# Two copies of the normed activations by token instead of three, and a seventh buffer for rows of the u table

### What is the reference?

```python
h = rmsnorm(x, norm2) * (1 + sc2) + sh2          # normed activations, by token
eidx, gates = ...                                # 8 heads x 16 picks for each token
a = einsum('td,thkd->thk', h, u_tab[eidx])       # a row of u (1024 floats) for every pick
coef = gates * gelu(a)
y = einsum('thk,thkd->td', coef, v_tab[eidx])    # a row of v for every pick
x = x + g2 * y
```

### Which lines change?

`h2` has two slots instead of three, so the block-to-slot map `H2BUF` takes the place of `XBUF` for it; the 4 KB of each partition that come free hold a seventh u buffer. The sum of squares of the sample blocks, whose elementwise output goes to `h2` and isn't read, writes it into slot 1. The v buffers stay at six.

```diff
-U_SLOTS = G + 2
+U_SLOTS = G + 3
 V_SLOTS = G + 2
 ...
 XBUF = [0, 1, 2, 0, 1, 2]
+H2BUF = [0, 0, 1, 0, 0, 1]
 ...
-        h2 = sb("h2", [P, 3, D])
+        h2 = sb("h2", [P, 2, D])
 ...
-                        act.activation(h2[:, XBUF[t], 512 * b:512 * b + 512], psum[slot("h2tok", t, b)][:, 0:512], ACT.Copy)\
+                        act.activation(h2[:, H2BUF[t], 512 * b:512 * b + 512], psum[slot("h2tok", t, b)][:, 0:512], ACT.Copy)\
 ...
-                        act.activation(h2_bank[:, b, :], h2[:, XBUF[t], 512 * b:512 * b + 512], ACT.Copy).then_inc(h2_placed, 1)
+                        act.activation(h2_bank[:, b, :], h2[:, H2BUF[t], 512 * b:512 * b + 512], ACT.Copy).then_inc(h2_placed, 1)
 ...
-                dve.tensor_tensor_reduce(h2[:, XBUF[t], :], xt, xt, 1.0, 0.0, ALU.mult, ALU.add, stat[:, 2:3]).then_inc(dve_done, counted())
+                dve.tensor_tensor_reduce(h2[:, 1, :], xt, xt, 1.0, 0.0, ALU.mult, ALU.add, stat[:, 2:3]).then_inc(dve_done, counted())
```

### What did one profiled run look like?

One profiled execution on the slowest core, in us unless ns is written; L12 is line 12 of the kernel. 1 busy time (PEld: TensorE's weight loads), 2 busy tenths in 40 slices (PEclk: granted clock), 3 DMA queues, 4 the chain that ended last, 5 costly groups with the idle time before them and its releaser, 6 DMA issues.

```text
span 2565.6 us, 19336 instructions
## 1 busy us (share of the span) xinstructions
PE 1880.6 (73%) x5234; PEld 832.6 (32%) x5234; DVE 1692.7 (66%) x3772; ACT 554.7 (22%) x1375; POOL 1523.2 (59%) x1562
## 2 busy tenths in 40 slices
PE   6879977677777545686667678677777777777776
PEld 3444444443232212233333234335322322222222
DVE  0327885785999546557779657576968786554444
ACT  1432223221121102212222112222222211111111
POOL 2005564666777444566656656466677777677774
PEclk8979988898999867898889888888989999999999
DMA  9919997999999999899899999789999999999998
GB/s 340 342 68 355 402 343 245 352 403 389 385 409 409 402 393 376 319 394 406 329 405 380 362 374 398 272 306 389 362 381 409 409 409 409 369 410 410 409 410 320
DMA packets 295970, 939.88 MB, mean 366 GB/s; under 512 B 30692, under 2 KB 44360, under 8 KB 295864
## 3 DMA queue, kind: packets, MB, share of 16 engines
q0 software_dynamic: 222496, 809.28, 81.3%
q1 hardware_dynamic: 71304, 127.38, 13.6%
q10 hardware_dynamic: 2064, 2.00, 0.2%
HBM read 936.55 MB, written 2.00 MB: 366 GB/s over the span
## 4 chain that ended last, share of the span: by engine, by line
DMA 26%; DVE 22%; PE 19%; POOL 15%; issue 8%; ACT 4%; SPq 1%; DVEq 0%; ACTq 0%
DMA vbuf<-in_peer_v_dram,eidx 11%; DVE ubuf L2152 10%; DMA ubuf<-in_peer_u_dram,eidx 9%; POOL vbuf L2209 7%; POOL ubuf L2209 7%; PE ysum L1239 7%; PE bank L953 4%; DMA wring<-in_w_mod_dram 3%; DVE acc L2145 2%; PE bank L1172 2%; PE bank L1205 1%; DMA wring<-in_w_in_dram 1%; SPq L849 1%; PE bank L896 1%; ACT hT L1362 1%
## 5 line engine op out<-in xcount | busy, mean ns | idle before, releaser
L1239 PE MATMUL ysum<-vbuf,diag 128*128 128x512 f32 x2364 | 1199.4, 640 | 360.2 <-DMA vbuf<-in_peer_v_dram,eidx 257.8
L2152 DVE CUSTOM_DVE_ANT_0 ubuf<-ubuf,h_bank 128x1024 f32<-128x1024 f32 x768 | 910.1, 1219 | 365.4 <-DMA ubuf<-in_peer_u_dram,eidx 348.9
L2209 POOL DMA_INDIRECT ubuf<-in_peer_u_dram,eidx x768 | 743.6, 968 | 590.3 <-DVE dot L2152 245.9
L2209 POOL DMA_INDIRECT vbuf<-in_peer_v_dram,eidx x768 | 766.2, 998 | 403.0 <-issue 191.4
L1239 PEld LDWEIGHTS ysum<-vbuf,diag 128*128 128x128 f32 x2364 | 435.6, 200 | 1077.7 <-DMA vbuf<-in_peer_v_dram,eidx 588.1
L1626 ACT ACTIVATE act_dot<-dot 128x4 f32<-128x4 f32 x192 | 39.4, 205 | 1258.6 <-DVE dot L2152 1257.2
L2145 DVE SCALAR_TENSOR_TENSOR acc<-vbuf,coef,acc 128x1024 f32<-128x1024 f32 x171 | 219.4, 1283 | 68.0 <-DMA vbuf<-in_peer_v_dram,eidx 57.2
L1637 ACT ACTIVATE diag<-ident,coef 128x128 f32<-128x128 f32 x591 | 201.5, 393 | 246.7 <-DVE coef L2157 198.7
L953 PE MATMUL bank<-wring,hT 128*128 128x512 f32 (+1 forms) x432 | 194.7, 608 | 20.2 <-DMA wring<-in_w_in_dram 10.6
L953 PEld LDWEIGHTS bank<-wring,hT 128*128 128x128 f32 x432 | 86.5, 203 | 124.2 <-issue 99.9
L896 PE MATMUL bank<-wring,cond 128*32 128x512 f32 x288 | 53.3, 878 | 59.2 <-DMA wring<-in_w_mod_dram 52.4
(11 more groups left out here) (287 smaller groups left out, 1304.9 us busy)
## 6 DMA issues: line engine op xcount, KB each, us to landing
wring<-in_w_mod_dram SPq DMA_DIRECT2D x19, 2048.0 KB, 18.9
wring<-in_w_in_dram SPq DMA_DIRECT2D x11, 2048.0 KB, 19.7
wring<-in_w_out_dram SPq DMA_DIRECT2D x7, 2048.0 KB, 19.0
wring<-in_peer_w_q_dram SPq DMA_DIRECT2D x7, 2048.0 KB, 18.7
ubuf<-in_peer_u_dram,eidx POOLq DMA_INDIRECT x768, 8.8
vbuf<-in_peer_v_dram,eidx POOLq DMA_INDIRECT x768, 8.8
wring<-in_w_in_dram SPq DMA_DIRECT2D x4, 1664.0 KB, 16.4
ubuf<-in_w_mod_dram SPq DMA_DIRECT2D x3, 2048.0 KB, 14.5
```

Source lines behind the costliest of these rows:

```text
L1239: mm = pe.matmul(ysum[:, b, :], diag[:, (n - 1) % DIAGS, :], vbuf[:, pick % V_SLOTS, 512 * b:512 * b + 512], start=first and r == rows[0], ...
L2152: dve.tensor_tensor_reduce(ubuf[:, n % U_SLOTS, :], ubuf[:, n % U_SLOTS, :], h2_bank[:, :, :].rearrange("p b n -> p (b n)"), 1.0, 0.0, ALU ...
L2209: pool.indirect_dma_start(buf[:, n % slots, :], None, rows, bass.IndirectOffsetOnAxis(eidx[:, t % 2, p:p + 1], 0))\
```

### What were the times without the change?

| what | value |
|---|---|
| median of 3 runs | 2570.84 us (2569.37 to 2576.28) |
| span of the profiled execution (its only time on record) | 2565.6 us |
| PE busy | 1880.6 us (73%) |
| DVE busy | 1692.7 us (66%) |
| POOL busy | 1523.2 us (59%) |
| ACT busy | 554.7 us (22%) |
| moved by DMA | 939.88 MB, mean 366 GB/s |
| queue q0 (the gathers) | 809.28 MB, 81.3% of 16 engines' span |
| DVE idle before the dot products, until a u row landed | 348.9 us |

### Faster or slower?

The edit saved 0.96% of the run time.

With two copies of the normed activations and seven u buffers the kernel takes 2548.41 us (median of 4 runs, 2544.87 to 2550.43), against 2571.78 us for the kernel before in the same comparison. The ratio is 0.9904, with a 95% interval of 0.9887 to 0.9921: about 1% faster. The profiled executions differ by 18.9 us (spans of 2565.6 and 2546.7 us), and the trace can only account for those 18.9.

A forecast was written before the change was run, and what follows sets the result against it. Full-rate transfers bound about a third of the span; elsewhere GpSimd waits on dot products while VectorE does mixer work. Recovering 10% of the 159 us shortfall, about 16 us, gives 2571 - 16 = 2555 us, range 2534 to 2571 us.

The forecast's parts named there:

- 2555 us, with a range of 2534 to 2571: Whole kernel: 2571 us less about 16 us recovered; faster by over 0.3% given 0.60, within 0.3% given 0.32.
- The two-slot array of normed activations costs nothing: Normed activations: a token's PSUM copy starts its groups, and the slot's next writer comes later on the same engine; cost nothing.
- One u fetch goes ahead, and often the v fetch behind it, which saves up to 2.5 us for each wait: GpSimd's dot-product waits, 245.9 us in 138: a seventh buffer frees fetches of about 1.25 us each, up to 2.5 us.
- The v side keeps six buffers and has waits of its own, which the u waits hide: GpSimd's v fetches: 173.6 us of waits on TensorE, partly hidden by the u waits, limit the gain.
- 10% of the 159 us of holes come back: Slices 7 to 35: of about 159 us shortfall against 409 GB/s, 10% is recovered, about 16 us.
- The stretches that run at 409 GB/s, a third of the span and the last 600 us above all, gain nothing: Where transfers run at 409 or 410 GB/s, about a third of the span, earlier permission buys nothing.
- The way to the other side: rows taken earlier push weight blocks and v rows back: Shared queues: TensorE gets rows later, a tenth more v wait, 17 us, giving 2588 us; slower by over 0.3% given 0.08.

### Why the prediction held, and where its reasons were off

The main cause of the 23 us: a u row may be asked for one dot product earlier, and the v row behind it goes along. With all of the change in place but the old wait, the kernel took 2574.02 us, 1.0005 of the time before. With the u fetch alone set free and the v fetch held to the old wait, it took 2559.52 us, 0.9947; with both free it takes 0.9904. Where the time is won can be seen at the start of a block: after VectorE has stood about 10 us for the last v row of the block before, the first 24 rows of block 4 took 57.3 us before and 54.7 us after.

- *2555 us, with a range of 2534 to 2571.* Measured 2548.41 us. The direction and the mechanism held; the size was too small, 16 us against 23. That it came so near is luck, since its main factor was a guess (see below).
- *The two-slot array of normed activations costs nothing.* Right: with all of the change in place but the old wait, the time was that of the kernel before (2574.02 us, interval 0.9990 to 1.0020).
- *One u fetch goes ahead, and often the v fetch behind it, which saves up to 2.5 us for each wait.* The pairing was right, and both parts count: 0.53% of the time for the u row, 0.43% more when the v row may follow it. The 2.5 us were far too high a bound: the profile's 18.9 us are 0.14 us for each of the 138 waits. Letting only the v fetch pass, by issuing it ahead of the u fetch with six u buffers, gave 1.0016: the v rows came earlier (TensorE's wait for them fell from 257.8 to 91.8 us), but it then waited 238.4 us instead of 68.3 for coefficients that hang on the u rows, which VectorE now got later (its wait for them rose from 348.9 to 396.8 us).
- *The v side keeps six buffers and has waits of its own, which the u waits hide.* Right, and larger than it sounds: GpSimd's wait for dot products fell by 149 us and its waits for v buffers rose by 137 us.
- *10% of the 159 us of holes come back* (holes: what the transfers fall short of 409 GB/s in the middle of the span, expressed as time). This is the step that was mis-sized. No row gave the tenth; it was a guess. In the profile 19 of the 159 us came back (12%), and by the medians the gain is 23 us (15%).
- *The stretches that run at 409 GB/s, a third of the span and the last 600 us above all, gain nothing.* Right, though only 10 of the 40 slices of the page, a quarter, read 409 or 410. From the 33rd dot product of block 4 to the first of block 5 it took 255.95 us before and 255.91 us after. In the last 600 us the profile gained 2.0 of its 18.9 us, all of it after the first dot product of block 5, at whose start the transfers have a hole (a slice at 369 GB/s before, at 387 now).
- *The way to the other side: rows taken earlier push weight blocks and v rows back.* The crowding is there and small: a u row lands 9.4 us after its issue instead of 8.8 (median), a v row 9.3 instead of 8.8, and weight blocks take 20.4 us instead of 19.7 (w_in) and 19.5 instead of 19.0 (w_out). But TensorE's wait for v rows, which this rival has grow, fell by 30 us (257.8 to 228.1). The 17 us that it put on this are a tenth of another wait, GpSimd's for v buffers (173.6 us); that one did grow, by 122 us, while the kernel became faster.

Where did the rest of the 149 us go? It wasn't lost to the new wait: a kernel with a seventh v buffer as well (in which the first sample block of each layer computes with the activations of the second, to make room) cut GpSimd's wait for v buffers from 348 to 204 us, its wait for dot products rose from 97 to 233 us, and the time can't be told from that of the change (0.9891 against 0.9904, with overlapping intervals). With the seventh buffer on the v side alone, the one wait fell by 75 us, the other rose by 69 us, and the time was 0.9972. So on this engine, which issues both kinds of fetches in order, the two waits were exchangeable: most of what was taken from one appeared in the other. Which work of VectorE and TensorE sets that pace in the mixers was not tested and stays open, and so does how the 0.43% of the v fetch divides between v rows that land earlier and u fetches that no longer stand behind it.

### What carries over to other kernels?

The idle time of an engine that only issues transfers isn't a budget: here 149 us of one wait were worth some 20 us, since nearly all of it came back in the next wait in order. Nor do the consumers' waits for the rows give the price: VectorE's, with the wait for coefficients, fell by 22 us here, but by 20 us also in a kernel with seven u buffers that issued the v rows one pick later and gained only 0.14%. What told the causes apart were kernels that gave back one permission at a time. Before a difference at one place of two traces is put down to a change, ask whether that place varies between kernels of equal time, and at which clock it ran: here the coefficients of one group at the start of block 3 came 3.5 us earlier, which looked like the change, and 3.0 us of it were 16 matmuls at another granted clock (1.00 instead of 0.65). Where two streams shared an in-order queue, room for one more buffer was worth more here on the stream that starts the chain of dependence, the u rows that the coefficients hang on (0.96%, against 0.28% on the v side), and a buffer added after that on the other stream brought nothing that could be measured.

### What did the runs show of the hardware?

A gather of 512 KB took 4.1 us at the least from its issue to landing, and 8.8 us in the median before. With seven u buffers the median was 9.4 us for u rows, while the kernel became faster; so a longer landing time in such a row need not mean a slower kernel.

The Trainium skill, in "DMA: Bandwidth & Descriptors", section "Anatomy of one DMA — SWDGE (gpsimd) path", gives about 2.0 us and bytes/436e3 for one transfer issued by GpSimd, which makes an estimate of 3.2 us for 512 KB. The 4.1 us of the quickest gather here stand above it, and the medians are more than twice as long; for the lead that a chain of gathers needs, the trace's number is the one to use.

GpSimd issued gathers back to back every 1.24 us (0.94 us busy and 0.30 us of issue), and the transfers ran at 409 to 410 GB/s in the fullest slices, which is 1.28 us for 524,288 bytes. By these numbers, issuing is only 3% faster than moving the rows, an estimate of 0.04 us made up with each fetch after a stop of several us. Rows asked for ahead of the stop carry the transfers over it: 400 instead of 354 GB/s after VectorE's stop at the start of block 4.

The same 16 matmuls at the start of block 3 took 8.88 us at a granted clock of 0.65 of full speed, 7.55 us at 0.77 and 5.85 us at 1.00, in executions of kernels whose TensorE work is the same.
